# Hybrid SSD decoder on 8 Trainium2 cores: early loads into free tiles, w_in in five wide column blocks, and half of the sample-row work moved one slot later

## The chip, the cores and the metric

The kernel runs as one launch on the 8 cores of one Trainium2 chip. Core b computes prompt sequence b (2048 positions) and 16 of the 128 sample (decode) rows; the cores do not talk to each other. The metric is the device time of the slowest core in microseconds (us).

## What is computed

One layer of a hybrid decoder, for prompts (2048 fresh positions) and for sample rows (one position with stored histories), with shared weights:

```python
hn = rmsnorm(x, norm1_w)
z, xbc, dt_raw, v = split(hn @ w_in)               # w_in is 1024 x 4120: z 1536 | xBC 2048 | dt 24 | v 512
xbc = silu(causal_dwconv(xbc, conv_buf, conv_w, conv_b))       # width 4
y_ssd = ssd_scan(xs, softplus(dt_raw + dt_bias), -exp(a_log), bm, cm, h0)   # 24 heads x 64, chunk 128
y_ssd = grouped_rmsnorm((y_ssd + d_skip * xs) * silu(z))
y_pool = pool_mixer(v, pool_buf, ...)              # trailing means over 2/4/8/16 minus the token, linear map
x = x + concat(y_ssd, y_pool) @ w_out
u = causal_dwconv(rmsnorm(x, norm2_w) @ w_up, ffn_buf, ...)    # width 3
x = x + (silu(gate) * val) @ w_down;  y = rmsnorm(x, final_norm_w)
```

All new states (SSM, conv, pool, FFN conv) are outputs too.

## The kernel before

Everything is a hand-written order of instructions per engine, tied by semaphores. The first part (the mixer) walks through **slots** c = -4 to 16; slot c holds the SSD work of chunk c (128 positions), the output projection of chunk c-2, and the w_in products of the tile of 256 positions that comes next (two slots for each tile: t = c // 2 + 1, so slots -2 and -1 make tile 0). The second part is the FFN, in tiles of 512.

In every slot each engine goes through a fixed list of steps; a step whose chunk or tile does not exist is empty. So an engine that waits for one thing holds back everything behind it. The steps that matter here:

- **TensorE** (PE): `group_mm` (L477) makes one group of 128 w_in columns for a tile, ten groups for each slot, in the order of `CONV_ORDER`: in slot -2 the channel groups 14, 15, 0, 1, 2, 3, 4, 5 and pool groups 0 and 1, in slot -1 the groups 12, 13, 6 to 11 and pool groups 2 and 3. `gate_mm` (L490) makes 512 z columns for one chunk, three times for each slot from slot -1 on. `hn_transpose` (L631) turns the normed rows of chunk c+4, `vector_transpose` (L737) turns the stage of small per-channel vectors, three times one after the other. Projection results alternate between PSUM banks 4 and 5 and wait until ScalarE has read the result before the last.
- **ScalarE** (ACT): `hn_square` (L1089), `rstd`, `hn_scale` (L1108) norm the rows of chunk c+4; `group_tap` (L1029 to L1037) reads each group out of PSUM; `group_silu` (L1052, L1063), `gate_silu` (L1142), the decay exponentials (L1015).
- **VectorE** (DVE): conv taps (L1438), three for each group, in pairs of groups; evictions; and at the head of slot 0 `smp_inputs` (L1679, L1681).
- **GpSimd** (POOL) issues the weight loads with a cast from float32 to bfloat16 (L1865 for the x/B/C/dt/v columns, seven blocks of 256 to 768 columns named in `XB`; L1904 for z, three blocks of 512), and later `load_out` (L1872) at slot 1, after the last sample store.
- **SyncE** (SP) issues the row loads: `xin` (L2049), one single tile for rows of chunks 0, 1, 2, ..., each load after the PE has transposed the chunk before. In slot -4 it also issues the small vectors (L1992), three broadcasts (L2001 to L2003), the conv history (L2005) and the two halves of the pool history (L2007).

The **sample rows** are woven into the same lists by `smp_tensor`, `smp_scalar` and `smp_vector`, which run a piece at a named point of a slot. Before the change: conv history transposes (L772) in slot -2, pool history transposes (L783) at the start of slot -1, then rows of raw values (L795), v (L801), activated values (L813), the pool map (L821) and the z products (L832), all in slot -1, mostly through PSUM banks 0 and 1. ScalarE copies them out (L1239, L1250, L1241, L1255, L1260). VectorE does the sample conv (L1649 to L1657), the windows (L1664 to L1668) and the history copies (L1636, L1641). `smp_group` (L756) runs the w_in products for the 16 sample rows beside each group; in slot -1 all ten stand ahead of the first `group_mm`.

The stored rows sit in parts of the weight tile `WA` that w_out fills later, in `x_tok[1]` (z rows), `zy[1]` (pool histories) and `xres` (conv histories). `x_tok[0]` and `zy[0]` are first written at the end of slot -2 and in slot -1.

Of the kernel before, what the change touches and what calls it, by code (L numbers as in the profile page):

```python
# [61 lines left out]
def build_pass(table):  # L62
# [97 lines left out]
    w_x_in = [signal(f"w_x_in{i}", 16) for i in range(7)]  # L160
    w_z_in = [signal(f"w_z_in{i}", 16) for i in range(3)]
# [56 lines left out]
    xin_ld = signal("xin_ld", 16)  # L218
    xres_ld = signal("xres_ld", 16)
# [67 lines left out]
    XB = [(1792, 2048), (0, 512), (512, 768), (2048, 2328), (1536, 1792), (768, 1536), (2328, 2584)]  # L287
# [117 lines left out]

    def heads(v, n):
        return bc(v.unsqueeze(2), [128, n, P])
# [54 lines left out]
    with nc.Block() as block:  # L462
# [18 lines left out]
        def gate_mm(e, c, b):  # L481
# [4 lines left out]
            if c == -1:  # L486
                e.wait_ge(*w_z_in[b].after())
# [27 lines left out]
        def yoff_mm(e, c, b):  # L515
# [8 lines left out]
            if c == 0 and b < 2:  # L524
                e.wait_ge(*smp_act.after("zs", 2 if b else 1))
# [42 lines left out]
        def state_mm(e, c, jj):  # L568
# [53 lines left out]
        def hn_transpose(e, c, half):  # L622
# [6 lines left out]
            for i in range(4):  # L629
                kc = half * 4 + i  # L630
                m = e.transpose(ps[:, 3 - half, i * 128:(i + 1) * 128], xin[:, kc * 128:(kc + 1) * 128], ident[:])  # L631
# [22 lines left out]
        def small_mm(e, c):  # L654
# [6 lines left out]
            if c == -2:  # L661
                e.wait_ge(*w_x_in[3].after())
# [84 lines left out]
        def smp_group(e, c, i):  # L747
# [4 lines left out]
            if c == -2 and i == 0:  # L752
                e.wait_ge(*smp_dve.after("hn", 1))
            e.wait_ge(*w_x_in[x_block(col)].after())
# [5 lines left out]
        def smp_dt(e):  # L760
            for kc in range(8):
# [3 lines left out]
        def smp_conv_history(e, half):  # L765
            if half == 0:
                e.wait_ge(*stc_ld.after())
                e.wait_ge(*smp_dve.after("dt_bias"))
            else:
                e.wait_ge(*smp_dve.after("stcT", 0))  # L770
            for q in range(8):
                m = e.transpose(ps[:, 1, q * 48:(q + 1) * 48],  # L772
# [3 lines left out]
        def smp_pool_history(e, c):  # L776
            if c == 0:
                e.wait_ge(*stp_ld.total())
                e.wait_ge(*smp_dve.after("stcT", 1))
            else:  # L780
                e.wait_ge(*smp_dve.after("stpT", c - 1))
            for i in range(2):
                m = e.transpose(ps[:, 1, i * 120:(i + 1) * 120], stp_tok[i][:, c * 128:(c + 1) * 128], ident[0:120, 0:120])  # L783
            m.then_inc(*smp_pe.did("stp_tr", c))

        def smp_raw_rows(e, q4):
            if q4 == 0:
                e.wait_ge(*smp_dve.after("stpT", 3))
# [15 lines left out]
        def smp_xbc_rows(e, q4):  # L804
            if q4 == 0:
                e.wait_ge(*smp_act.after("tok_raw", 3))
                e.wait_ge(*smp_act.after("xa"))
            elif q4 == 1:
                e.wait_ge(*smp_act.after("v_tok"))
            else:  # L810
                e.wait_ge(*smp_act.after("tok_xbc", q4 - 2))
            for q in range(4):
                m = e.transpose(ps[0:NS, q4 % 2, q * 128:(q + 1) * 128], xa_s[:, q4 * 4 + q, :], ident[:])  # L813
            m.then_inc(*smp_pe.did("tok_xbc", q4))

        def smp_pool_map(e):
# [3 lines left out]
            for g in range(4):  # L820
                m = e.matmul(ps[:, 0, g * NS:(g + 1) * NS], pw16[:, g, :], mTs[:, g, :])  # L821
            m.then_inc(*smp_pe.did("pool"))

        def smp_gate(e, b):
# [6 lines left out]
            for kc in range(8):  # L831
                m = e.matmul(ps[0:NS, 1 - b % 2, :], hnTs[:, kc, :], w_z_sb[:, kc, b * 512:(b + 1) * 512],  # L832
# [3 lines left out]
        def smp_tensor(e, c, point):  # L836
# [4 lines left out]
            elif c == -3 and point == "end":  # L841
                vector_transpose(e, 2)
            elif c == -2:
# [4 lines left out]
                elif point == "g6":  # L848
                    smp_conv_history(e, 0)
                elif point == "g8":  # L850
                    smp_conv_history(e, 1)
            elif c == -1:
                if point == 0:
                    smp_pool_history(e, 0)
                    for i in range(10):
                        smp_group(e, c, i)
                    smp_pool_history(e, 1)
                elif point == "g0":
                    smp_pool_history(e, 2)
                elif point == "g1":  # L860
                    smp_pool_history(e, 3)
                    smp_raw_rows(e, 0)
                elif point == "g2":
                    smp_raw_rows(e, 1)
                elif point == "g3":
                    smp_raw_rows(e, 2)
                elif point == "z1":
                    smp_raw_rows(e, 3)
                elif point == "g4":
                    smp_v_rows(e)  # L870
                elif point == "g5":
                    smp_xbc_rows(e, 0)
                elif point == "z2":
                    smp_xbc_rows(e, 1)
                elif point == "small":
                    smp_xbc_rows(e, 2)
                elif point == "g6":
                    smp_xbc_rows(e, 3)
                elif point == "g7":
                    smp_pool_map(e)  # L880
                elif point == "g8":
                    smp_gate(e, 0)
                elif point == "cb":
                    smp_gate(e, 1)
                elif point == "end":
# [3 lines left out]
        def _(e):  # L889
# [4 lines left out]
            for c in SLOTS:  # L894
# [4 lines left out]
                yoff_mm(e, c, 1)  # L899
                out_proj(e, c - 2, 0, 5)  # L900
                decay_mm(e, c, 2)
                yadd_mm(e, c, 0)
                ydiag_mm(e, c, 0)
                out_proj(e, c - 2, 5, 9)
# [4 lines left out]
                ydiag_mm(e, c, 1)  # L909
                out_proj(e, c - 2, 9, 13)  # L910
# [4 lines left out]
                ydiag_mm(e, c, 2)  # L915
                smp_tensor(e, c, 1)
# [3 lines left out]
                ydiag_mm(e, c, 3)  # L920
                out_proj(e, c - 2, 17, 22)
# [4 lines left out]
                ydiag_mm(e, c, 5)  # L926
                if c == NCH:
# [5 lines left out]
                smp_tensor(e, c, "g2")  # L933
# [4 lines left out]
                smp_tensor(e, c, "g3")  # L938
# [3 lines left out]
                smp_tensor(e, c, "z1")  # L942
# [1615 lines left out]
```

## Time and profile before

| | us |
|---|---|
| median of 3 runs (1284.36 to 1289.49) | 1285.31 |
| the profiled execution's own time | 1286.61 |
| its span (slowest core, core 7) | 1285.1 |
| spans of the 8 cores | 1254.4 (core 4) to 1285.1 (core 7) |
| PE / DVE / ACT / POOL busy, core 7 | 86% / 69% / 65% / 35% |

The rows of the trace, further below, are of core 7 unless they say otherwise. A timeline row is: start in us, duration in us, engine, line, operation, output<-input, count, and in brackets the idle time ahead of it and what ended it. Engine names with a q are the queue side of that engine (SPq issues transfers). Times of transfers are from issue to landing. PEclk is the granted clock of TensorE as a share of full speed. A row by windows is: the stretch and its length, then PE, PEld, DVE, ACT, POOL busy us with their counts, PEclk, DMA share, GB/s. A row of the DMA queue is: packets, MB, share of the 16 engines' time. A row of transfers ends with KB each and us to landing; a row of groups with busy us, mean ns of one, and idle time before.

### The profile page before, as it was taken

Reading aid. Unit: us, or ns where it says so; the run is one execution under the profiler, and the core shown is the slowest. Engines: PE = TensorE matmul, PEld = TensorE weight load, DVE = VectorE, ACT = ScalarE, POOL = GpSimd, SP = SyncE. Lnnn points to the kernel's source line nnn. Section 1 sums busy time; section 2 is a strip of 40 time slices with the busy share of each in tenths; the row PEclk is TensorE's granted clock in tenths of the full one; section 3 lists DMA queues with packets and bytes.
Section 4 is the critical chain, followed back from the end, with each engine's and each line's share of the span. In section 5 each row is a group of like instructions: output and inputs, shape, how many; then the busy total and the mean of one; then the engine's idle time right before and its main releaser. Section 6 shows DMA issues by size and latency. Waiting matters only on the chain. (4 is left out here: it accounts for less than half of the span.)

```text
span 1285.1 us, 30293 instructions; the slowest of 8 cores (1254.4 to 1285.1 us)
## 1 busy us (share of the span) xinstructions
PE 1100.7 (86%) x8103; PEld 652.8 (51%) x8103; DVE 889.4 (69%) x1687; ACT 839.2 (65%) x1864; POOL 454.9 (35%) x917
## 2 busy tenths in 40 slices
PE   1257878889888898988886699999999999999996
PEld 0145556656666665666664444444444444445542
DVE  0135577888888888888884616973895499358862
ACT  2146777768777776877774526883887488467741
POOL 4100333444454345445442307730651065013300
PEclk9958889999999999999998889999999999999998
DMA  9990155122212122212219928922200400120012
GB/s 114 129 125 20 22 105 109 50 73 79 79 64 84 44 75 76 83 59 83 75 39 187 192 66 172 167 57 96 85 2 17 180 1 2 66 92 34 2 33 94
DMA packets 63786, 100.66 MB, mean 78 GB/s; under 512 B 7969, under 2 KB 45785, under 8 KB 63508
## 3 DMA queue, kind: packets, MB, share of 16 engines
q0 software_dynamic: 28736, 30.07, 17.7%
q1 hardware_dynamic: 34788, 67.58, 15.8%
q8 instruction: 70, 1.15, 0.4%
q10 hardware_dynamic: 96, 1.08, 0.3%
q14 instruction: 96, 0.79, 0.2%
HBM read 104.09 MB, written 25.76 MB: 101 GB/s over the span
## 5 line engine op out<-in xcount | busy, mean ns | idle before, releaser
L2446 PE MATMUL ps<-hnA,WA 128*128 128x512 bf16 x1408 | 309.6, 380 | 5.5 <-DVE hnA L2211 3.1
L2204 DVE SCALAR_TENSOR_TENSOR A<-R,vecB,A 128x512 f32<-128x512 f32 x352 | 243.5, 746 | 34.3 <-ACT A L2350 27.8
L2446 PEld LDWEIGHTS ps<-hnA,WA 128*128 128x128 bf16 x1408 | 136.1, 98 | 168.1 <-issue 8.6
L477 PE MATMUL ps<-hnA,WA 128*128 128x256 bf16 x1280 | 180.0, 288 | 42.8 <-ACT Acc L1037 25.3
L1438 DVE SCALAR_TENSOR_TENSOR Acc<-Rst,vecA,Acc 128x256 f32<-128x256 f32 x384 | 165.4, 492 | 59.1 <-ACT Acc L1037 51.7
L2333 POOL COPY halo<-R 128x2 f32<-128x2 f32 x176 | 84.8, 482 | 277.5 <-ACT R L2349 272.2
L477 PEld LDWEIGHTS ps<-hnA,WA 128*128 128x128 bf16 x1280 | 125.7, 102 | 77.4 <-issue 54.0
L2259 PE MATMUL ps<-w_dn_sb,actT 128*128 128x512 bf16 x704 | 155.4, 379 | 1.8 <-DVE actT L2195 1.8
L2349 ACT ACTIVATE R<-ps 128x512 f32<-128x512 f32 x176 | 105.2, 598 | 53.1 <-PE ps L2446 39.6
L1797 POOL COPY Rst<-halo 128x3 f32<-128x3 f32 x128 | 29.9, 235 | 301.7 <-DVE Acc L1438 285.8
L2350 ACT ACTIVATE A<-ps,vecB 128x512 f32<-128x512 f32 x176 | 136.1, 773 | 0.0
L2259 PEld LDWEIGHTS ps<-w_dn_sb,actT 128*128 128x128 bf16 x704 | 68.6, 98 | 83.7 <-issue 4.7
L1015 ACT ACTIVATE EM<-ps,nacum 128x128 bf16<-128x128 f32 x384 | 110.4, 389 | 1.2 <-PE ps L512 0.9
L618 PE MATMUL ps<-WA,ycatS 128*128 128x512 bf16 x384 | 105.0, 397 | 0.2
L1420 DVE TENSOR_TENSOR EM<-EM,CBsb 128x512 bf16<-128x512 bf16 (+1 forms) x128 | 80.2, 648 | 28.8 <-ACT EM L1015 28.6
L2221 DVE TENSOR_TENSOR WA<-ps,WA 128x512 f32<-128x512 f32 (+1 forms) x34 | 22.9, 689 | 104.3 <-DMA WA<-x2s 58.6
L490 PE MATMUL ps<-WA,hnA 128*128 128x512 bf16 x384 | 94.7, 391 | 0.0
L1034 ACT ACTIVATE Rst<-ps 128x256 f32<-128x256 f32 x128 | 49.0, 383 | 58.6 <-PE ps L477 54.8
L510 PE MATMUL ps<-tri,dtA 128*128 128x128 bf16 x384 | 70.7, 223 | 11.2 <-ACT EM L1015 9.2
L2327 POOL COPY R<-halo 128x2 f32<-128x2 f32 x176 | 79.0, 449 | 1.1 <-POOL halo L2333 0.4
L1063 ACT ACTIVATE xc<-Acc,vecA 128x256 bf16<-128x256 f32 x96 | 44.9, 504 | 42.4 <-DVE Acc L1438 42.3
L511 PE MATMUL ps<-tri,dtA 128*128 128x128 bf16 x384 | 70.7, 223 | 0.0
(253 smaller groups left out, 1968.5 us busy)
## 6 DMA issues: line engine op xcount, KB each, us to landing
WA<-w_up POOLq DMA_DIRECT2D x10, 1024.0 KB, 20.2
xin<-x_p SPq DMA_DIRECT2D x16, 512.0 KB, 4.2
xres<-x_p SPq DMA_DIRECT2D x16, 512.0 KB, 4.9
x2s<-xres SPq DMA_DIRECT2D x16, 512.0 KB, 2.7
WA<-x2s SPq DMA_DIRECT2D x16, 512.0 KB, 4.0
y_p<-WA SPq DMA_DIRECT2D x16, 512.0 KB, 2.7
Hs<-st_ssm SPq DMA_DIRECT2D x48, 128.0 KB, 2.1
ssm_s<-Hs SPq DMA_DIRECT2D x48, 128.0 KB, 1.7
```

The source lines that it names most:

```text
L477: m = e.matmul(ps[:, bank, 0:T1], w_x_sb[:, kc, col:col + 128], hnT[t % 2][:, kc, :], start=kc == 0, stop=kc == 7)
L490: m = e.matmul(ps[:, bank, :], hnT[t % 2][:, kc, j * 128:(j + 1) * 128], w_z_sb[:, kc, b * 512:(b + 1) * 512], start=kc == 0, stop=kc == 7)
L618: m = e.matmul(ps[:, 6 + hh, :], lhs, w_out_sb[:, kc, hh * 512:(hh + 1) * 512], start=kc == 0, stop=kc == 15)
L1015: m = e.activation(EM[(6 * c + k) % 4][:, h % 4, :], ps[:, 2 + k % 2, (h % 4) * 128:(h % 4 + 1) * 128], AF.Exp, bias=nacum[t % 2][:, hj:hj ...
L1420: m = e.tensor_tensor(Mg, Mg, bc(CBsb[:, g, :].unsqueeze(1), [128, hi - lo, 128]), ALU.mult)
L1438: e.scalar_tensor_tensor(Acc[n % 6], Rst[n % 4][:, k:k + T1], cw(k, CONV_ORDER[n % 16]), Acc[n % 6], ALU.mult, ALU.add).then_inc(*conv_dve ...
L2204: e.scalar_tensor_tensor(At(half, fc), Rt(half, fc)[:, k:k + T2], fw(k, cc), At(half, fc), ALU.mult, ALU.add).then_inc(*up_dve.did(t, fc, ...
L2259: m = e.matmul(ps[0:n, b, :], actT[:, fc, j * 128:j * 128 + n] if j < SJ else actS[:, fc, :], w_dn_sb[:, fc, hh * 512:(hh + 1) * 512], sta ...
L2333: e.tensor_copy(halo2[:, cc, :], Rt(half, fc)[:, T2:T2 + 2]).then_inc(*up_pool.did(t, fc, half, "save"))
L2349: e.activation(Rt(half, fc)[:, 2:2 + T2], accp, AF.Copy).then_inc(*up_act.did(t, fc, half, "raw"))
L2350: e.activation(At(half, fc), accp, AF.Identity, scale=fw(2, cc), bias=fb(cc)).then_inc(*up_act.did(t, fc, half, "tap"))
L2446: m = e.matmul(ps[:, 2 * half + fc % 2, :].rearrange("p (a b) -> p a b", a=2), w_up_of(kc, cc), hnA[:, :, kc, :], start=kc == 0, stop=kc == 7)
```

## The change

It gives the rows of chunks 1 and 2 tiles of their own (`x_tok[0]` and `zy[0]`, still free then) and loads them, with the conv and pool histories, as the very first instructions of ScalarE's queue. SP then loads rows 384 to 511 (chunk 3) into `xin` in slot -3, after chunk 0 has been transposed, and none in slots -2 and -1. w_in comes in three blocks (1048, 768, 768 columns) plus two z blocks of 768; the three z products wait for block 0, 1, 1. All history transposes and copies move to the end of slot -3, through banks 0 and 1 in turn. The raw sample rows move later within slot -1. The activated rows, the pool map, the z products, the windows and `smp_inputs` move from slot -1 (and the head of slot 0) into slot 0, in banks 6 and 7.

```diff
-    w_x_in = [signal(f"w_x_in{i}", 16) for i in range(7)]
-    w_z_in = [signal(f"w_z_in{i}", 16) for i in range(3)]
+    w_x_in = [signal(f"w_x_in{i}", 16) for i in range(3)]
+    w_z_in = [signal(f"w_z_in{i}", 16) for i in range(2)]
-    XB = [(1792, 2048), (0, 512), (512, 768), (2048, 2328), (1536, 1792), (768, 1536), (2328, 2584)]
+    XB = [(1536, 2584), (0, 768), (768, 1536)]
+    xrow = {1: x_tok[0][:].rearrange("p j c -> p (j c)").bitcast(F32)[:, 0:D], 2: zy[0][:, 0:D]}
+    def rows_of(c):
+        return xrow.get(c, xin)
...
         def gate_mm(e, c, b):
-                e.wait_ge(*w_z_in[b].after())
+                e.wait_ge(*w_z_in[min(b, 1)].after())
...
         def yoff_mm(e, c, b):
             if c == 0 and b < 2:
-                e.wait_ge(*smp_act.after("zs", 2 if b else 1))
+                e.wait_ge(*smp_act.after("v_tok" if b else "tok_raw", *(() if b else (3,))))
...
         def state_mm(e, c, jj):
+            if c == 0:
+                e.wait_ge(*smp_act.after("zs", 1 + jj))
...
         def smp_xbc_rows(e, q4):
             if q4 == 0:
-                e.wait_ge(*smp_act.after("tok_raw", 3))
                 e.wait_ge(*smp_act.after("xa"))
+                e.wait_ge(*chan_act.after(0, "tok", 1))
+                e.wait_ge(*chan_dve.after(0, "Bz"))
             elif q4 == 1:
-                e.wait_ge(*smp_act.after("v_tok"))
+                e.wait_ge(*chan_act.after(0, "tok", 2))
+                e.wait_ge(*cb_act.after(0))
...
             elif c == -3 and point == "end":          # smp_tensor
+                for half in range(2):
+                    smp_conv_history(e, half)
+                for q in range(4):
+                    smp_pool_history(e, q)
                 vector_transpose(e, 2)
...
             elif c == -1:                             # smp_tensor: raw rows at g5, z2, small, g6; v rows at g7
+            elif c == 0:
+                yoff1: smp_xbc_rows 0; d0: 1; g0: 2; d1: 3; d2: smp_pool_map
+                g1: smp_gate 0; d3: smp_gate 1; d5: smp_gate 2
...
             if t == 0 and q == 0:                     # chan_tok
+                e.wait_ge(*hn_tr.after(1, 1))
...
             e.wait_ge(*(xrow_ld[c - 1].after() if c in xrow else xin_ld.after(c)))   # hn_square
...
             elif c == 0:                              # smp_scalar
+                e1: smp_decay; head, e2, t0, e3: smp_rows tok_xbc 0 to 3
+                t1: smp_pool_scale; table (after silu_table): smp_gate_silu 0, 1, 2
...
         @block.scalar
+            e.dma_start(out=xrow[1], in_=x_p[128:256, :]).then_inc(*xrow_ld[0].did())
+            e.dma_start(out=stc_tok, in_=st_conv.rearrange("b k c -> (b k) c")).then_inc(*stc_ld.did())
+            for q in range(2):
+                e.dma_start(out=stp_tok[q], in_=stp_flat[q * 120:(q + 1) * 120, :]).then_inc(*stp_ld.did(q))
+            e.dma_start(out=xrow[2], in_=x_p[256:384, :]).then_inc(*xrow_ld[1].did())
             e.wait_ge(*const_dve.after("eps"))
...
             elif c == -3 and point == "end":          # smp_vector
+                smp_conv_history2 0, 1; smp_pool_history2 0 to 3
...
             elif c == -1 and point == "c23":
+                smp_conv(e)
             elif c == 0 and point == "head":
+                smp_windows(e)
+            elif c == 0 and point == "c23":
                 smp_inputs(e)
...
-            for b in range(3):
-                e.dma_start(out=w_z_sb[:, :, b * 512:(b + 1) * 512],
+            for b in range(2):
+                e.dma_start(out=w_z_sb[:, :, b * 768:(b + 1) * 768],
...
         @block.sync
-                if is_normed(c + 4):
-                    wait(e, hn_tr, c + 3, 1)
+                n = 3 if c == -3 else c + 4
+                if is_normed(n) and c not in (-2, -1):
+                    wait(e, hn_tr, 0 if n == 3 else n - 1, 1)
```

The lines of the form "point: piece" stand for `elif point == ...` branches with one call each.

## Rows read from the trace of the kernel before

**Rows 1.** First PE instruction of slot 0 on core 4.
```profile
116.68 0.23 PE L510 MATMUL ps<-tri,dtA 128*128 128x128 bf16 x1
```
**Rows 2.** Windows to slot -3, -2, -1, 0; last ACT's first half of slot 0.
```profile
0.00:51.28 51.28, 5.95 (x35) 5.11 (x36) 4.52 (x15) 9.77 (x17) 19.64 (x38) 1.00 1.00 124
51.28:95.75 44.47, 23.68 (x208) 17.99 (x209) 15.61 (x31) 14.75 (x32) 3.88 (x16) 0.64 0.96 123
95.75:140.31 44.56, 34.59 (x287) 22.56 (x285) 23.71 (x63) 25.98 (x62) 5.65 (x16) 0.83 0.07 20
140.31:173.40 33.09, 27.11 (x283) 19.66 (x283) 20.61 (x48) 26.90 (x70) 9.05 (x19) 0.95 0.17 35
141.07:155.45 14.38, 9.84 (x146) 7.94 (x144) 8.56 (x17) 14.10 (x42) 4.71 (x3) 1.00 0.23 34
```
**Rows 3.** Waits of 0:141 us: waiter <- releaser, total, times, longest.
```profile
PE ps L477 <- ACT Acc L1037: 15.2, 1, 15.2
ACT CBsb L1180 <- PE ps L698: 2.0, 1, 2.0
```
**Rows 4.** Timeline: vector transposes, last w_in issue, chunk 2's norm, three ACT points.
```profile
16.46 0.42 PE L737 MATMUL ps<-ident,stage_v 112*128 112x112 f32 x1 [16.46 <-DMA stage_v<-pool_scale]
29.98 0.38 PE L737 MATMUL ps<-ident,stage_v 88*128 88x88 f32 x1 [6.35 <-DMA stage_v<-ffn_conv_w]
39.12 0.87 POOL L1904 DMA_DIRECT2D WA<-w_in  x1 [5.77 <-issue]
50.02 0.35 PE L737 MATMUL ps<-ident,stage_v 88*128 88x88 f32 x1
69.47 1.06 ACT L1089 ACTIVATE junk<-xin 128x1024 bf16<-128x1024 f32 x1 [15.48 <-DMA xin<-x_p]
98.72 0.38 ACT L1225 ACTIVATE ycatS<-ps 128x256 f32<-128x256 f32 x1 [2.02 <-PE ps L756]
113.08 0.60 ACT L1142 ACTIVATE zy<-ps 128x512 f32<-128x512 f32 x1 [5.17 <-PE ps L490]
141.07 1.28 ACT L991 ACT_TABLE_LOAD   x1
```
**Rows 5.** Transfers: xin over the span, xin of chunk 2, last w_in block.
```profile
xin<-x_p SPq DMA_DIRECT2D x16, 512.0 KB, 4.2
xin<-x_p SPq DMA_DIRECT2D x1, 512.0 KB, 19.0
WA<-w_in POOLq DMA_DIRECT2D x1, 1024.0 KB, 59.1
```
**Rows 6.** GpSimd's DMA queue in 0:100, 50:70, 70:92, 178:206 us.
```profile
q0 software_dynamic: 10976, 8.57, 83.5%
q0 software_dynamic: 1857, 1.71, 96.6%
q0 software_dynamic: 2867, 2.51, 89.3%
q0 software_dynamic: 2110, 4.19, 94.9%
```
**Rows 7.** Groups of 80:141 us: busy, mean ns, idle before.
```profile
L832 PE MATMUL ps<-WA,hnTs 128*16 128x512 bf16 x24 | 5.7, 379 | 0.9 <-ACT x_tok L1260 0.9
L813 PE MATMUL ps<-ident,ycatP 128*16 128x128 f32 x16 | 2.8, 307 | 2.0 <-ACT WA L1241 2.0
L1241 ACT ACTIVATE WA<-ps 16x512 f32<-16x512 f32 x4 | 2.3, 570 | 0.0
L1260 ACT ACTIVATE x_tok<-ps 16x512 f32<-16x512 f32 x3 | 1.7, 576 | 0.9 <-PE ps L832 0.9
L1255 ACT ACTIVATE ycatTs<-ps,vecA 128x16 bf16<-128x16 f32 x4 | 0.8, 288 | 0.0
L1679 DVE TENSOR_TENSOR WA<-WA,dt_s 16x1536 f32<-16x1536 f32 x1 | 1.7, 1741 | 0.0
L772 PE MATMUL ps<-ident,WA 48*128 48x48 f32 x16 | 2.1, 306 | 2.1 <-DVE dt_s L1632 2.1
```

More of the change, by code:

```diff
@@ L218, in build_pass @@
     xin_ld = signal("xin_ld", 16)
+    xrow_ld = [signal(f"xrow_ld{i}", 16) for i in range(2)]
     xres_ld = signal("xres_ld", 16)
@@ L630, in hn_transpose @@
                 kc = half * 4 + i
-                m = e.transpose(ps[:, 3 - half, i * 128:(i + 1) * 128], xin[:, kc * 128:(kc + 1) * 128], ident[:])
+                m = e.transpose(ps[:, 3 - half, i * 128:(i + 1) * 128], rows_of(c)[:, kc * 128:(kc + 1) * 128], ident[:])
             m.then_inc(*hn_tr.did(c, half))
@@ L661, in small_mm @@
             if c == -2:
-                e.wait_ge(*w_x_in[3].after())
+                e.wait_ge(*w_x_in[0].after())
                 e.wait_ge(*const_dve.after("vec", 2))
@@ L753, in smp_group @@
                 e.wait_ge(*smp_dve.after("hn", 1))
+                e.wait_ge(*smp_dve.after("stpT", 2))
             e.wait_ge(*w_x_in[x_block(col)].after())
@@ L760, in smp_dt @@
         def smp_dt(e):
+            e.wait_ge(*smp_dve.after("stpT", 3))
             for kc in range(8):
@@ L767, in smp_conv_history @@
                 e.wait_ge(*stc_ld.after())
-                e.wait_ge(*smp_dve.after("dt_bias"))
-            else:
-                e.wait_ge(*smp_dve.after("stcT", 0))
+            e.wait_ge(*smp_dve.after("hn", half))
             for q in range(8):
-                m = e.transpose(ps[:, 1, q * 48:(q + 1) * 48],
+                m = e.transpose(ps[:, half, q * 48:(q + 1) * 48],
                                 stc_tok[:, (half * 8 + q) * 128:(half * 8 + q + 1) * 128], ident[0:48, 0:48])
@@ L787, in smp_raw_rows @@
             if q4 == 0:
-                e.wait_ge(*smp_dve.after("stpT", 3))
+                e.wait_ge(*smp_dve.after("dt_bias"))
                 e.wait_ge(*smp_act.after("Rs"))
@@ new lines, in smp_tensor @@
+                elif point == "g5":
+                    smp_raw_rows(e, 0)
+                elif point == "z2":
+                    smp_raw_rows(e, 1)
+                elif point == "small":
+                    smp_raw_rows(e, 2)
+                elif point == "g6":
+                    smp_raw_rows(e, 3)
+                elif point == "g7":
+                    smp_v_rows(e)
+            elif c == 0:
+                if point == "yoff1":
+                    smp_xbc_rows(e, 0)
+                elif point == "d0":
+                    smp_xbc_rows(e, 1)
+                elif point == "g0":
+                    smp_xbc_rows(e, 2)
+                elif point == "d1":
+                    smp_xbc_rows(e, 3)
+                elif point == "d2":
+                    smp_pool_map(e)
+                elif point == "g1":
@@ L882, in smp_tensor @@
                     smp_gate(e, 0)
-                elif point == "cb":
+                elif point == "d3":
                     smp_gate(e, 1)
-                elif point == "end":
+                elif point == "d5":
                     smp_gate(e, 2)
@@ L1071, in chan_tok @@
             wait(e, ssd_pool, 2 * t - 3, "xw")
-            if t == 1 and q == 0:
+            if t == 0 and q == 0:
+                e.wait_ge(*hn_tr.after(1, 1))
+            elif t == 1 and q == 0:
                 e.wait_ge(*z_st.after())
@@ L1080, in hn_square @@
                 return
-            e.wait_ge(*xin_ld.after(c))
+            e.wait_ge(*(xrow_ld[c - 1].after() if c in xrow else xin_ld.after(c)))
             wait(e, norm_act, c - 1, "sq")
@@ L1139, in gate_silu @@
             wait(e, y_tr, c - 1, b)
-            if c == 0 and b == 0:
+            if c == -1 and b == 0:
+                e.wait_ge(*hn_tr.after(2, 1))
+            elif c == 0 and b == 0:
                 e.wait_ge(*smp_dve.after("mTs", 3))
@@ L1339, in _ @@
                 silu_table(e, c)
+                smp_scalar(e, c, "table")
                 if c % 2:
@@ L1695, in smp_vector @@
             elif c == -3 and point == "end":
+                for half in range(2):
+                    smp_conv_history2(e, half)
+                for q in range(4):
+                    smp_pool_history2(e, q)
                 vector_copy(e, 2)
@@ L1892, in _ @@
                    allow_small_or_imprecise_dtypes=True).then_inc(*const_made.did("invc"))
-            for i in range(2, 7):
-                load_x(e, i)
+            load_x(e, 1)
+            load_x(e, 2)
             e.memset(halo[:], 0.0).then_inc(*init_pool.did("halo"))
@@ L2004, in smp_sync @@
                 load_vectors(e, 1)
-                e.dma_start(out=stc_tok, in_=st_conv.rearrange("b k c -> (b k) c")).then_inc(*stc_ld.did())
-                for q in range(2):
-                    e.dma_start(out=stp_tok[q], in_=stp_flat[q * 120:(q + 1) * 120, :]).then_inc(*stp_ld.did(q))
             elif c == -3:
```

143 lines of the change are left out of this document (49 added, 94 removed).

## Prediction, before the changed kernel was run

> **What bounds the kernel now.** I read the spans of the cores first. The eight cores do the same work, yet the fastest ends at 1254.4 us and the slowest, core 7, at 1285.1. Then I looked where they part. Slot 0, the first with decay matmuls, begins at 116.7 us on core 4 [rows 1] and at 140.3 on core 7 [rows 2]. From there to the end core 4 takes 1137.7 us and core 7 takes 1144.8. So 23.6 of the 30.7 us between them are lost before slot 0, and what the lead-in gives on the slowest core should come through nearly whole. The metric is core 7's lead-in.
>
> The table by slot shows that lead-in in three stretches [rows 2]. Up to 51.3 us PE is busy for 6 us; then slot -2 takes 44.5 us with PE busy for 24 at a granted clock of 0.64; slot -1 takes 44.6 us. The DMA share is 1.00 and 0.96 in the first two and 0.07 in the third. It looks like a kernel bound by its weight load, but the waits say something narrower. The longest wait of PE in slot -2 is 15.2 us for ScalarE [rows 3], and ScalarE at that time stands 15.5 us in front of the norm of chunk 2, for a row load of 0.5 MB [rows 4]. That load takes 19.0 us beside the weight stream, and 4.2 is the median over the span [rows 5]. No group product waits for a block of w_in. In slot -1 the pool history goes back and forth between PE and VectorE through one bank ahead of the first z product, and ScalarE waits 5.2 us for that product [rows 4].
>
> **The change part by part,** for core 7, against the profiled execution's 1286.6 us, which stands 1.3 above the median of 1285.3.
>
> Start of slot -2, now 51.3. Four things must be there. Rows of chunk 1 now go out in the first microsecond instead of behind the histories on one SP queue. Block 0 has 1048 columns, 2.15 MB as bfloat16. The weight queue needs 83.5 us of all engines for 8.57 MB (0.13 of it pool weights), 9.7 us for each MB; in 70 to 92 us, where most pieces are 1 KB, it is 0.893 x 22 / 2.51 = 7.8; for w_out's 2 KB pieces 0.949 x 28 / 4.19 = 6.3; in 50 to 70 us it is 0.966 x 20 / 1.71 = 11.3 [rows 6]. Pieces of 1.5 and 2.1 KB lie between the second and the third, but the lead-in is crowded, so I take 7.8 and keep 6.3 and 11.3 as bounds. Block 0 is then in after about 4 + 17 + 9 us for rows and histories beside it = 30. The third is new on the path: the vector transposes are a chain, each load waiting for the transpose before it. They ran at 16.5, 30.0 and 50.0 [rows 4]; one hop took 13.5, so the third could run at 43.5. The last are the history transposes, moved in front of it on PE: 24 small ones, some 4.6 us with their copies, which fit ahead of the third hop if the histories are in by 35. I take 46; 36 if the hops shrink, 51 if the third stays where it is. Gain 5.
>
> Slot -2, 44.5 us long. Away go the 15.2 us, provided that chunk 2's rows are in, and the conv history: 2.1 us of PE and 2.1 of waiting [rows 7]. That leaves 25.1, so slot -1 begins at 71.
>
> Slot -1, through ScalarE's hand-over points. It began its sample copies 3.0 us into the slot, at 98.7; 0.4 of that goes with the history pair ahead, so 73.7 now. It was free for the first z gate 9.2 us later and then idled 5.2 [rows 4]. PE's z product now follows the first two groups directly, with no history in between, and is ready in time, so that gate starts at 83. From that gate to slot 0 ScalarE took 141.1 - 113.1 = 28.0 us. Work of 2.3 + 0.8 + 1.7 = 4.8 leaves [rows 7], and with it four waits for PE, 5.7 in all and none longer than 2.0 [rows 3], since they stand behind the 5.7 us of z products and the 2.8 us of row transposes. Remains 17.5. The sample conv (about 4.3 us of VectorE) moves from a place where it was covered into the middle of the conv pairs, but the windows (3.7) leave that place, so this is even. Slot 0 begins for ScalarE at 100.4 instead of 141.1: 40.7 us earlier. The second z product is wanted at about 87. The last weights landed at 39.1 + 59.1 = 98.2 [rows 4, 5]; the stream shortens by 83.5 - 66 = 17, so they land at 81. If they cost 6.3 it is 68, if 11.3 it is about 110.
>
> Slot 0 gets what left. ScalarE runs almost without a gap in the first half of it, 14.1 busy of 14.4 us [rows 2], so its 4.8 us are fully exposed, and I add 1 for the third z product, which waits for the copy of the first. VectorE gets the two scalings of the sample rows, 1.7 us each [rows 7], between conv pairs where nothing hides them: 3.5. Together 9. Least 3, if VectorE's part hides behind ScalarE's; most 17, if PE's 8.8, ScalarE's 4.8 and VectorE's 3.5 stand in line.
>
> Queues. ScalarE issues five transfers first, 2 to 9 us; the cover is that nothing of chunk 0 is transposed before 16.5 [rows 4]. SP loses three issues. POOL issues five w_in transfers instead of ten and no longer stands at the ring for the last (39.1 [rows 4]); nothing waited for it. The store of the z rows is awaited by ScalarE at the end of slot 0 and the w_out load by the last sample store: both come about 15 us or more after their data, in a slot that has grown too, so I cost them at nothing; uncovered, each costs its lateness one for one.
>
> Sum: -40.7 + 9 = -31.7, thus 1254.9, and 1.3 less for the median: **1254**.
>
> **Rivals.**
> *The rows come late again.* Rows of chunk 2 are now the last of five transfers on one ring, 1.9 MB, beside a stream of wider pieces. For: 0.5 MB took 19.0 us while weights streamed [rows 5]. Against: they are issued 45 us earlier. With a landing at L, ScalarE needs the 26.3 us that it took from chunk 2's norm to the end of slot -2, less 4.2, and 29.3 for slot -1: slot 0 at L + 51.4. L of 50 costs nothing; L of 65 gives slot 0 at 116.4, so -24.7 + 9: about 1270.
> The Trainium skill (DMA: Bandwidth & Descriptors, Queues, rings and completion order) says that an engine takes turns between queues by packets of some 9 to 17 descriptors, which would make each turn dearer with wide pieces; the 19.0 us beside 4.2 agree with a load that waits for turns.
> *Width buys nothing.* In 50 to 70 us pieces of mixed width were no cheaper than narrow ones (11.3 against 9.7 [rows 6]). The stream then still ends at 98, the second z product waits there, and from it to slot 0 remain 24.1 us less 11.3 of moved products, transposes and their waits: 111. That is -29 + 9: 1265.
> The Trainium skill (the same page, Specifications) puts the least size for full rate at 512 B, which the old blocks just met; by that rule this rival is the outcome. The cost for each MB falling to 6.3 at 2 KB speaks against it.
> *The moved work takes most of it back.* Slot 0 grows by 17, the upper bound above, and rows come at 66 to 77: 1279 to 1290, for half of its chance less than a measurable gain.
> *Slower.* The place is ScalarE's norm of chunk 2 in slot -2, with everything behind it. If the ring starves until the stream is done, and the stream costs the 11.3 of 50 to 70 us, L is near 99: slot 0 at 150, +10 + 9: 1304. It decides from L = 82 on.
>
> **How the numbers follow.** Forecast case 0.57 (1240 to 1263); late rows 0.20 (1258 to 1276); width buys nothing 0.12 (1262 to 1268); most taken back 0.06; slower 0.05. Range 1241 to 1273: below it is a start of slot -2 at 36 with slot 0 growing by 3, above it the last two cases and the end of the second. What a measurement here can tell from no change is 0.5%, 6.4 us. Faster by more than that: 0.57 + 0.20 + 0.12 + 0.03 = 0.92; same 0.03; slower 0.05.
>
> **What would show it.** Right: PE's first group at 43 to 48, no wait of ScalarE for rows of chunk 2, the last w_in block in at about 81, slot 0 from about 100 on core 7, a slot 0 of about 42 us, and 1138 to 1145 us plus that growth behind its start on every core. Wrong: a wait of ScalarE for rows in slot -2 beyond 50 us; a z product waiting for weights near 98; a wait for the histories holding slot -3; slot 0 longer than 50; or cores whose later part has grown by other than the 9 us.

## The result, and the profile after the change

The changed kernel takes 1276.16 us (median of 4 runs, 1275.84 to 1279.96) beside 1285.07 for the kernel before on the same chip: a ratio of 0.993, 95% interval 0.990 to 0.996. It is faster, by 9 us where 31 were forecast, and lies outside the stated range of 1241 to 1273. The profiled execution took 1276.43.

The spans of the eight cores:

```profile
core 0: 1266.3 us, clock 0.964
core 1: 1266.1 us, clock 0.968
core 2: 1266.3 us, clock 0.962
core 3: 1272.1 us, clock 0.962
core 4: 1259.5 us, clock 0.964
core 5: 1274.9 us, clock 0.960
core 6: 1259.5 us, clock 0.973
core 7: 1272.3 us, clock 0.966
```

Before, the fastest core ended at 1254.4 and the slowest at 1285.1; now 1259.5 and 1274.9. Core 7 gained 12.8 us, core 4 lost 5.1, and core 5 is now last in this execution (in the three others it is core 6, 3 and 7, at 1274.3 to 1278.4). The change made the cores alike more than it made them fast. The windows of core 7 (columns as in [rows 2]), for the time up to slot -2, slot -2, slot -1 and slot 0:

```profile
0.00:47.02 47.02, 10.21 (x60) 7.81 (x61) 7.11 (x19) 9.78 (x17) 15.20 (x33) 1.00 1.00 140
47.02:74.00 26.98, 18.54 (x213) 14.89 (x210) 15.02 (x31) 15.03 (x33) 3.93 (x16) 0.81 1.05 90
74.00:119.85 45.85, 24.23 (x217) 16.94 (x218) 16.02 (x43) 20.59 (x48) 2.68 (x13) 0.78 0.68 78
119.85:162.00 42.15, 34.47 (x327) 22.92 (x325) 27.60 (x65) 32.12 (x84) 12.54 (x22) 0.96 0.14 31
```

Against [rows 2]: the first stretch fell from 51.3 to 47.0 us and slot -2 from 44.5 to 27.0, near the forecast 46 and 25.1. Slot -1 should have taken 29 and takes 45.9, with a DMA share of 0.68 where it was 0.07: the weight stream now reaches into it. Slot 0 grew from 33.1 to 42.2. The points of that lead-in on core 7's timeline (PE, and ScalarE's norm of chunk 2):

```profile
46.45 0.38 PE L746 MATMUL ps<-ident,stage_v 88*128 88x88 f32 x1 [7.49 <-DMA stage_v<-ffn_conv_b]
47.02 1.86 PE L484 MATMUL ps<-hnA,WA 128*128 128x256 bf16 x8
49.61 1.06 ACT L1096 ACTIVATE junk<-zy 128x1024 bf16<-128x1024 f32 x1
53.83 0.36 PE L766 MATMUL ps<-hnTs,WA 128*128 128x16 bf16 x8 [3.20 <-DMA WA<-w_in]
...
80.27 3.57 PE L484 MATMUL ps<-hnA,WA 128*128 128x256 bf16 x16
97.53 3.57 PE L497 MATMUL ps<-WA,hnA 128*128 128x512 bf16 x8 [13.69 <-DMA WA<-w_in]
104.89 1.89 PE L497 MATMUL ps<-WA,hnA 128*128 128x512 bf16 x8 [1.75 <-DMA WA<-w_in]
119.85 0.22 PE L517 MATMUL ps<-tri,dtA 128*128 128x128 bf16 x1
```

The norm of chunk 2 follows at once, where it stood 15.5 us before [rows 4]. The first two groups of slot -1 are done at 83.8, and there the first z product was to run; it waits 13.7 us for its weights. Core 7's weight queue in 0 to 100, 50 to 70 and 70 to 92 us, and its transfers up to 110 us:

```profile
q0 software_dynamic: 5258, 8.26, 87.5%
...
q0 software_dynamic: 1171, 1.77, 104.6%
...
q0 software_dynamic: 1317, 1.94, 104.3%
```
```profile
WA<-w_in POOLq DMA_DIRECT2D x4, 1536.0 KB, 77.2
WA<-w_in POOLq DMA_DIRECT2D x1, 2096.0 KB, 38.0
...
zy<-x_p ACTq DMA_DIRECT2D x1, 512.0 KB, 20.1
```

Half as many packets carry the same bytes and cost no less: 87.5 / 8.26 = 10.6 us for each MB, against 83.5 / 8.57 = 9.7 in [rows 6]. The rows of chunk 2 took 20.1 us beside the stream, but issued at the start they are long in.

In most executions of the experiments below one die ran at a lower granted clock, so their total times are set side by side only within one chip, and "the steadier die" stands for the median, over the executions in which its clock held, of the slowest core of the other die.

### The profile page after: what moved, and what is told of

Same layout as the page of the kernel before. It is cut to its first block and busy times, and to the rows that moved or that the text cites. A ratio compares the mean times of both kernels' runs of the same rounds, so it can differ in the third digit from the quotient of the medians.

```text
span 1274.9 us, 30294 instructions; the slowest of 8 cores (1259.5 to 1274.9 us)
## 1 busy us (share of the span) xinstructions
PE 1103.6 (87%) x8103; PEld 654.9 (51%) x8103; DVE 892.1 (70%) x1687; ACT 839.3 (66%) x1864; POOL 450.5 (35%) x912
## 5 line engine op out<-in xcount | busy, mean ns | idle before, releaser
L2264 PEld LDWEIGHTS ps<-w_dn_sb,actT 128*128 128x128 bf16 x704 | 68.6, 98 | 83.8 <-issue 4.7
L497 PE MATMUL ps<-WA,hnA 128*128 128x512 bf16 x384 | 93.4, 388 | 13.5 <-DMA WA<-w_in 13.5
L517 PE MATMUL ps<-tri,dtA 128*128 128x128 bf16 x384 | 71.9, 225 | 10.3 <-ACT EM L1020 8.4
```

The lines of the kernel that those rows point to most:

```text
L497: m = e.matmul(ps[:, bank, :], hnT[t % 2][:, kc, j * 128:(j + 1) * 128], w_z_sb[:, kc, b * 512:(b + 1) * 512], start=kc == 0, stop=kc == 7)
L2264: m = e.matmul(ps[0:n, b, :], actT[:, fc, j * 128:j * 128 + n] if j < SJ else actS[:, fc, :], w_dn_sb[:, fc, hh * 512:(hh + 1) * 512], sta ...
```

## The experiments

Three numbers are read from each trace, as the least, the mean and the most of the eight cores: when the last w_in packet ended ("stream end"), the packet time of the stream in us of all 16 engines for each MB of bf16 ("price"), and the first decay matmul ("slot 0"). e1 to e8 ran on one chip, e9 to e12 on a second, e13 to e18 on a third; the first two lines are of the runs above. Each trace is of one execution. The changed kernel was traced three times, and the mean of slot 0 came out at 116.9, 112.2 and 114.4; so a difference of less than some 4 us between two single traces shows little.

| | stream end | price | slot 0 |
|---|---|---|---|
| before | 81.4 / 92.3 / 98.4 | 8.3 / 9.2 / 9.9 | 116.7 / 128.6 / 140.3 |
| changed | 98.6 / 101.4 / 104.3 | 9.0 / 9.6 / 10.4 | 113.9 / 116.9 / 119.9 |
| e1 narrow | 83.8 / 93.4 / 101.8 | 8.3 / 9.2 / 10.0 | 92.7 / 105.4 / 114.1 |
| e2 wide alone | 99.0 / 102.3 / 105.4 | 9.1 / 9.7 / 10.4 | 136.0 / 138.9 / 140.6 |
| e3 no z load | 63.5 / 66.8 / 70.0 | 8.5 / 9.2 / 9.8 | 99.3 / 103.3 / 107.4 |
| e4 late z | 95.4 / 99.1 / 102.1 | 8.7 / 9.3 / 10.0 | 106.7 / 110.8 / 115.7 |
| e5 changed | 91.3 / 96.9 / 101.4 | 8.3 / 9.2 / 10.1 | 107.4 / 112.2 / 115.8 |
| e6 1024 columns | 96.2 / 100.4 / 103.6 | 9.0 / 9.4 / 9.8 | 114.2 / 116.5 / 119.8 |
| e7 narrow, late z | 81.7 / 92.9 / 101.4 | 8.3 / 9.2 / 9.9 | 93.9 / 107.1 / 114.9 |
| e8 early loads alone | 92.2 / 97.1 / 103.3 | 9.1 / 9.6 / 10.2 | 113.2 / 119.0 / 125.2 |
| e9 w_up rows | 67.1 / 69.6 / 72.2 | 6.6 / 6.7 / 6.8 | 86.5 / 90.7 / 95.9 |
| e10 w_up rows, narrow | 72.9 / 76.0 / 80.5 | 7.5 / 7.8 / 8.2 | 82.2 / 87.3 / 93.7 |
| e11 narrow | 90.8 / 96.0 / 100.0 | 8.8 / 9.4 / 9.9 | 103.3 / 108.9 / 113.5 |
| e12 narrow, late z | 87.8 / 96.0 / 99.9 | 8.8 / 9.4 / 10.0 | 100.8 / 108.5 / 116.3 |
| e13 w_up + 32 bytes | 68.8 / 70.5 / 72.4 | 6.6 / 6.7 / 6.8 | 86.2 / 90.2 / 95.0 |
| e14 w_up + 64 bytes | 68.6 / 70.5 / 72.2 | 6.6 / 6.8 / 6.8 | 88.3 / 90.3 / 95.7 |
| e15 changed | 94.8 / 98.8 / 102.2 | 8.5 / 9.3 / 10.0 | 110.1 / 114.4 / 118.5 |
| e16 narrow, late z | 85.1 / 94.2 / 99.2 | 8.3 / 9.3 / 9.9 | 95.8 / 107.2 / 113.2 |
| e17 w_up at w_in's pitch | 76.1 / 79.8 / 85.0 | 7.2 / 7.5 / 7.8 | 93.0 / 95.9 / 100.1 |
| e18 w_in at 16384 bytes | 70.6 / 72.0 / 73.2 | 6.7 / 6.8 / 7.0 | 88.9 / 92.9 / 95.7 |

### Which part does what: e1, e2, e3, e8

**e1, the changed kernel with the old narrow blocks.**

```diff
-    XB = [(1536, 2584), (0, 768), (768, 1536)]
+    XB = [(1792, 2048), (0, 512), (512, 768), (2048, 2328), (1536, 1792), (768, 1536), (2328, 2584)]
-            for b in range(2):
+            for b in range(3):      # z blocks of 512, a wait for each
```

> The changed kernel with w_in again in its ten narrower blocks (seven of 256 to 768 columns, three z blocks of 512), all else as changed. Theory A (the stream's time is set by its bytes and by what all cores draw at once, not by the width of a piece): the last w_in block lands within 4 us of the changed kernel's 100 to 104, the first z product starts some 5 us earlier because it waits for 512 columns instead of 768, time 1270 to 1277. Theory B (wide pieces made the stream slower): last block at 80 to 98 as in the kernel before, slot 0 begins 8 us or more earlier, time 1262 to 1270. Theory C (wide pieces are cheaper and something else slowed the stream): last block at 110 or later, time 1280 or more.

**e2, the kernel before with the wide blocks alone** (the three XB blocks and two z blocks of 768).

> The kernel before with only the blocks widened. Theory A: last w_in block as before, 80 to 98 depending on the core; the first group waits longer for its first block (1048 instead of 256 columns) but is behind the rows of chunk 1 anyway; time 1282 to 1290. Theory B: last block at 95 to 104 on all cores, and products wait for weights; time 1288 to 1298. Theory C: the stream ends 10 us or more earlier, time 1275 to 1283.

**e3, the changed kernel with no z load.**

```diff
-                e.dma_start(out=w_z_sb[:, :, b * 768:(b + 1) * 768],
-                            in_=w_in_v[:, :, b * 768:(b + 1) * 768]).then_inc(*w_z_in[b].did())
+                e.memset(w_z_sb[:, 4 * b:4 * b + 4, :], 0.01).then_inc(*w_z_in[b].did())
```

> The changed kernel without the z columns of w_in: they are filled with a constant by GpSimd instead of loaded, so z, the gate and all that follows are not the reference's. It takes away the wait of the z products, which I hold for the whole of the miss. If so, slot 0 begins at 100 +-4 on core 7 (changed: 119.9), and the time is 20 us under the changed kernel's, 1255 to 1260. If another wait steps in its place (rival: ScalarE or VectorE need slot -1 at its old length), slot 0 begins at 110 or later and the time is 1266 or more.

**e8, the kernel before with the early rows and histories alone** (the five issues of ScalarE, `xrow`, and SP's skip of slots -2 and -1).

> The kernel before with only the early loads: rows of chunks 1 and 2 and the histories first on ScalarE's queue, blocks and sample work as before. It keeps the narrow stream and drops the 15 us stall. Slot -2 starts at about 47, slot 0 at 115 to 122 where it was 140 (the history transposes and the sample work still in slots -2 and -1), slot 0 is 33 us long as before and not 42; time 1264 to 1272. Rival (the sample move carries its weight): 1274 or more, behind the changed kernel with narrow blocks.

e3 is the test of the forecast's chain. Core 7's z products and slot 0 in it:

```profile
76.96 1.89 PE L497 MATMUL ps<-WA,hnA 128*128 128x512 bf16 x8 [0.23 <-ACT Acc L1042]
86.39 2.91 PE L497 MATMUL ps<-WA,hnA 128*128 128x512 bf16 x8
91.98 1.89 PE L497 MATMUL ps<-WA,hnA 128*128 128x512 bf16 x8
102.74 0.22 PE L517 MATMUL ps<-tri,dtA 128*128 128x128 bf16 x1
```

With the z weights out of the way slot 0 begins at 102.7 on core 7 and at 103.3 in the mean, 8.9 before the changed kernel's on the same chip (e5); the forecast for PE was 140.3 - 40.7 = 99.6. In e5 the z products of a core wait for their weights 8.2 us in the mean (1.6 to 16.3), so the wait accounts for the gain. It is not the only place where the stream holds PE. In e5 core 7 loses most of its time earlier, at the second block in slot -2, and then waits little for z:

```profile
62.02 0.36 PE L766 MATMUL ps<-hnTs,WA 128*128 128x16 bf16 x8 [12.08 <-DMA WA<-w_in]
...
91.88 3.57 PE L497 MATMUL ps<-WA,hnA 128*128 128x512 bf16 x8 [1.23 <-DMA WA<-w_in]
```

All eight cores wait for that second block, 2.8 to 7.6 us in the first trace of the changed kernel and 2.1 to 14.4 in e5. e3's total was forecast 20 us under the changed kernel's, at 1255 to 1260; on the steadier die it is 1262.2, 12.2 under e5.

e1 has slot 0 6.8 us before e5 in the mean. Its stream ends 3.5 earlier, at the same 9.2 us for each MB, and its first z product asks for only 512 columns; which of the two gives more was not separated. On the steadier die e1 takes 1267.8, the changed kernel (e5) 1274.4, e2 1287.3 and the kernel before 1284.6. Width by itself has nothing to show for it: e2 ends its stream 10 us later in the mean than the kernel before does in the trace above, and starts slot 0 10.3 later. That trace is of another chip, though, and the two totals of one chip lie within each other's spread. On the slowest core slot 0 begins as before (140.6 and 140.3); it is the fast cores that lost.

e8 has nothing but the early loads and takes 1270.9 on the steadier die, no more than the whole change: its slot 0 is later than e5's (119.0 and 112.2 in the mean), and it has no sample work to pay back (from there to the end the four cores of that die take 1142.7 us in the mean, and 1148.7 in e5). So on that die the early loads are worth 13.7 us of 1284.6, the moved work 3.1 more (e8 to e1), and the wide blocks take 6.6 back (e1 to e5). Of the moved work little is left because it mostly changes its place: from e8 to e1 slot 0 begins 9.7 us earlier on these four cores and what follows takes 6.1 longer.

e8 shows one more thing. Its first weight packet starts at 7.1 to 7.8 us, and so it does in the changed kernel (7.1 to 8.3); in the kernel before and in e2 it is 4.0 to 4.5. The early loads take the engines first, and the stream starts 3.2 to 3.5 us later in the mean.

### Where the z products stand, and other widths: e4 to e7

**e4, all three z products and their reads behind the eighth group of slot -1.**

```diff
-        for what, i in (("g", 0), ("g", 1), ("z", 0), ("g", 2), ...
+        late = [("g", i) for i in range(8)] + [("z", b) for b in range(3)] + [("g", 8), ("g", 9)]
+        for what, i in late if c == -1 else (
```

> The changed kernel with the three z products and their reads of slot -1 moved behind that slot's eighth group, so that the groups run while the z columns are still on their way. If the in-order wait for z weights is the cost, PE works through what it stood waiting for and only the load's end at 104 remains: slot 0 at 108 to 112, time 1265 to 1270. If the stream's end alone sets it, 1272 to 1276. Rival: the new order costs ScalarE, which then reads z right ahead of slot 0: 1276 or more.

**e5, the changed kernel unaltered**, as the measure on this chip.

> The changed kernel itself once more, beside the runs below on the same chip, as their yardstick. Stream end 98 to 105 us on every core, slot 0 from 113 to 120 and 42 us long, ratio to the kernel before 0.990 to 0.996.

**e6, blocks of 512 and 1024 columns.**

```diff
-    XB = [(1536, 2584), (0, 768), (768, 1536)]
+    XB = [(1536, 2584), (0, 512), (512, 1536)]
+                lo, hi = ((0, 512), (512, 1536))[b]      # z blocks
```

> The changed kernel with blocks of 512 and 1024 columns in place of 768 (x 1048, 512, 1024; z 512, 1024), so still five transfers. Theory B1 (any piece wider than about 1 KB is dear in the crowded lead-in): last w_in block at 98 or later as in the changed kernel, time within 4 us of it. Theory B2 (it is the 1.5 KB pieces, and 2 KB pieces would go as w_out's do, 6.3 us for each MB): last block at 90 or earlier on most cores, time 5 to 10 us under the changed kernel's.

**e7, the edits of e1 and e4 together.**

> The changed kernel with both mends at once: ten narrower w_in blocks and the three z products behind the eighth group of slot -1. The two address the same wait, so they should not add up in full: slot 0 at 92 to 112 by core, mean 3 to 8 us before that of the narrow blocks alone, time 1262 to 1268, and under both kernels. If z late costs ScalarE time right ahead of slot 0, no earlier than the narrow blocks alone.

e4 has slot 0 1.4 us before e5, and on the steadier die 1271.2 against 1274.4. That is the way one would expect if groups that need no z weights fill part of the wait, but both differences are within the scatter, and the 4 us and more that were expected did not come. e6 asks only 512 columns for the first z product, but its last transfer of 1024 columns makes the second z product wait as well (3.3 to 4.5 us on six of the eight cores). Its slot 0 is at 116.5, inside the scatter of the changed kernel, and on the steadier die it takes 1275.9 against 1274.4: still wider gains nothing, and whether it costs is not shown. e7 is no earlier at slot 0 than e1 (107.1 and 105.4), where 3 to 8 us were expected, and takes 1269.2 against 1267.8: when the weights come in narrow blocks, little is left for the late order to cover.

None of these kernels loads the z columns earlier in the stream, in front of the x columns of the later groups; that way round the wait was not tried.

### What the stream's price hangs on: e9, e10, e13, e14, e17, e18

I had taken 7.8 us for each MB, the price of one stretch of w_in's stream, because w_out's 2 KB pieces cost even less, 6.3 [rows 6]. Either w_out's place in time was special or w_in is. These kernels read other weights, or w_in's memory in another shape, with the same number of bytes and blocks.

**e9, the first 4120 columns of w_up in place of w_in** (rows 22528 bytes apart). **e10, the same with e1's narrow blocks.**

```diff
-    w_in_v = w_in.rearrange("(k p) c -> p k c", p=128)
+    w_in_v = w_up_v
```

> The changed kernel with its five wide weight transfers taken from the first 4120 columns of w_up instead of from w_in, so every product with w_in is another and the outputs that hang on it are not the reference's. The bytes and widths are the same; only the pitch of the rows differs, 22528 bytes (a multiple of 512) for 16480 (not one of 64). Theory P (the lead-in's dear pieces are dear because each w_in row starts off such a boundary, as w_out's do not): 6.3 to 7.5 us for each MB, last block at 85 or earlier. Theory Q (they are dear because the cores all draw at once at the start): 9 to 10.4 and last block at 95 to 104, as before.

> The same source w_up with the ten narrower blocks; outputs again not the reference's. Theory P: with rows on the boundary the wide blocks win, so this ends 4 us or more behind the wide ones. Theory Q: within 8 us before the wide ones, as with w_in (means 94 against 100).

**e13 and e14, w_up's columns from 8 on and from 16 on**, 32 and 64 bytes further.

```diff
+    w_in_v = w_up_v[:, :, 8:8 + INC]        # e14: 16
```

> As the run with w_up's rows in wide blocks, but columns 8 to 4127 of w_up, so that every row of every block starts 32 bytes behind a multiple of 256. Outputs are again not the reference's. Theory P1 (the start of a row counts): back to 8.5 us or more for each MB, stream end 90 or later, time 1268 or more. Theory P2 (the tensor or its pitch counts, not the start): 6.6 to 7 us for each MB, end at 72, time 1258 to 1264.

> The same with columns 16 to 4135: rows start 64 bytes behind a multiple of 256. Outputs not the reference's. If the step that counts is 64 bytes, this goes as w_up unshifted (6.6 to 7 us for each MB). If it is larger than 64 bytes, it goes as the shift by 32 bytes. P2: no change either way.

**e17, w_up's memory read as rows of 4120 numbers**, the 16480 bytes of w_in. **e18, w_in's memory read as rows of 4096**, 16384 bytes, with the x columns taken 24 further left.

```diff
+    w_in_v = w_up.rearrange("r c -> (r c)")[0:D * INC].rearrange("(k p c) -> p k c", p=128, c=INC)       # e17
+    w_in_v = w_in.rearrange("r c -> (r c)")[0:D * 4096].rearrange("(k p c) -> p k c", p=128, c=4096)     # e18
```

> The changed kernel with its wide weight transfers from the first 4.2 million elements of w_up, taken as rows of 4120, so another tensor at w_in's own pitch of 16480 bytes. Outputs not the reference's. Pitch theory: 9 us or more for each MB, stream end 95 or later on most cores. Place theory: 6.6 to 6.9 and an end at 72, as with w_up's own rows.

> The changed kernel with its wide weight transfers from w_in's own memory, but taken as rows of 4096 elements (16384 bytes), x, B, C, dt and v columns 24 further left to fit. Outputs not the reference's. Pitch theory: cheaper than 8 us for each MB if the odd pitch was the cause (a pitch that is a power of two could be as dear in its own way: then 9 or more with e17 dear too). Place theory: 9 us or more for each MB, with e17 cheap.

These kernels compute with other numbers, so their streams are compared first, and their total times are rougher evidence. Core 7's weight queue in 0 to 100 us, in e9, e10, e17 and e18 in turn:

```profile
q0 software_dynamic: 5776, 8.57, 57.1%
```
```profile
q0 software_dynamic: 10976, 8.57, 66.2%
```
```profile
q0 software_dynamic: 5776, 8.57, 63.4%
```
```profile
q0 software_dynamic: 5776, 8.57, 58.7%
```

The bytes are the same in all four. With w_up's rows the wide stream costs 57.1 / 8.57 = 6.7 us for each MB, which is w_out's class, and the narrow one 66.2 / 8.57 = 7.7: width is worth 1.0 there. With w_in's rows it is worth nothing. A start 32 or 64 bytes further changes next to nothing (58.7 and 57.6% on core 7, beside 57.1). The Trainium skill (DMA: Bandwidth & Descriptors, How a descriptor splits into AXI transactions) says that for a piece which does not start on a multiple of 256 bytes the first transaction starts at the multiple below, and the bytes in front are fetched and not used. By that rule e13 and e14 would pay a little. The three shares leave room for no more than 3%, and not for the 40% that w_in costs above w_up.

e18 reads w_in's own memory and costs 6.8: the place of the tensor is not the cause either. e17 gives w_up the pitch of w_in, and 0.8 of the 2.6 us between 6.7 (e13) and 9.3 (e15), all on one chip, comes with it. So the pitch of 16480 bytes is in it, and alone doesn't make the whole. Why the same pitch costs 7.5 in one tensor and 9.2 to 9.6 in the other these runs don't settle.

One thing more is in the traces. The price of w_in's stream is not even in time. Core 7's weight queue in 70 to 80 and in 80 to 85 us of the changed kernel, and in 50 to 60 us of e9:

```profile
q0 software_dynamic: 431, 0.65, 102.8%
...
q0 software_dynamic: 443, 0.67, 104.3%
...
q0 software_dynamic: 1041, 1.58, 107.2%
```

With the same pieces at the same pitch it is 15.8 us for each MB in the first stretch and 7.8 in the second; e9 has 6.8. The eight cores rise and fall together: their mean is 14.7 in 15 to 20 us, 7.1 in 35 to 40, 13.2 in 50 to 60 and 7.3 in 80 to 85, with the same ups and downs, if smaller, in e15 (14.0, 7.2, 9.7 and 6.9), while in e9 it stays between 6.0 and 7.1 from 10 to 70 us. So the dear price belongs to certain parts of w_in's stream and not to all of it. That all cores then read the same rows at the same time would fit; how the rows of eight cores fall in the memory, and what one core alone would pay, was not tried.

e9 also shows what the forecast was worth with a cheap stream (6.7 us for each MB; it had 7.8). Its slot 0 begins at 90.7 in the mean and slot -2 at 35.8 on core 7, the 36 that I had kept as the lower end; it takes 1261.98 where the kernel before takes 1298.98 on that chip: 37 us. e18 has 1274.8 against 1306.4, 32, but that is one execution of the kernel before (seven others on that chip have a median of 1311.3). Note e10: its stream ends 6 us later than e9's, yet slot 0 comes 3 us earlier and the total is 1254.8 (two runs), 7 below e9. Even where width is cheaper, blocks of the size in which they are used were worth more here.

### Is there a better version: e11, e12, e15, e16

**e11 is e1 and e12 is e7 once more**, on the chip of e9; **e15 (the changed kernel) and e16 (e7)** run side by side on another.

> The changed kernel with the ten narrower blocks, once more beside the next run. Ratio to the kernel before 0.985 to 0.989 if the chip is undisturbed.

> Narrow blocks and z products late, once more. On the undisturbed die it had the lowest mean over the cores (1257 against 1260) and not the lowest slowest core (1269 against 1268), so I expect the two within 4 us of each other, and both 8 us or more under the changed kernel's 0.993.

> The changed kernel as yardstick for the next run: 0.990 to 0.996 of the kernel before.

> Narrow blocks and late z products: 0.982 to 0.991 of the kernel before and 5 us or more under the changed kernel of this call. If it is within 2 us of the changed kernel, the narrow stream's earlier end is not what the slowest core waits for.

e12 has a ratio of 0.986 (0.982 to 0.991) to the kernel before; the changed kernel had 0.993 (0.990 to 0.996), on another chip. Side by side e16 takes 1293.9 and e15 1300.7, 6.8 us less, with slot 0 7.2 us earlier in the mean. That difference stands on one die only. On the steadier die the mean of the cores is 1259.1 against 1263.4, but its slowest core is the same (1269.2 and 1269.9). e11 and e12 can't be told apart (1287.1 and 1284.3). The early loads with the old narrow blocks are what pays. The moved work adds some 3 us to that on the steadier die of the one chip where it was tried (1270.9 for e8, 1267.8 for e1, and their executions overlap), and the late z nothing that these runs can show.

## Why the prediction missed

**What bounds the kernel.** Half right. That slot 0's start is what sets the slow cores was right: core 7 gained 20.5 us there (140.3 to 119.8), of 40.7 forecast. But the forecast treated core 7 alone. What had set the cores apart was the rows: before, ScalarE's norm of chunk 2 ran at 69.5 on core 7 and at 51.3 on core 4. With the rows early on every core, what holds all of them is the stream's end. Core 4 had its slot 0 at 116.7 and has it at 113.9 now, less than the growth of slot 0, so it lost 5.1 us. The mean over cores went from 128.6 to 116.9. That no group product waits for a block of w_in, as read from the kernel before, no longer holds: all eight cores now wait for the second block.

**Start of slot -2** 46: it is 47.0, and the third vector transpose at 46.5 is the last thing it waits for, as said. **Rows of chunk 2**: no wait, as forecast; the late rows did not come. **Slot -1's start** 71: 74.0. One of the 3 us comes with slot -2's start, and a wait for the second block (3.2 at 53.8) covers the rest, the first sign of the dear stream.

**The price of the stream is the step that failed.** I took 7.8 us for each MB and let the last weights land at 81. It is 9.6 (9.0 to 10.4 by core, core 7 the dearest), they landed at 98.6 to 104.3, and the first z product of core 7 waited 13.7 us and the second 1.8 where the forecast had none: 15.4 of the 20.2 us by which PE's slot 0 (119.8) missed 99.6. Another 3.0 are slot -1's late start. e3 takes the z weights away and finds 102.7. The 7.8 was the price of one stretch, 70 to 92 us, and the step took it for the whole stream on the strength of w_out's 2 KB pieces. Those were near in size only, and in the changed kernel the same stretch costs 1.043 x 22 / 1.94 = 11.8. The row to go by was the stream's own 9.7 [rows 6]: it leaves the end at 98, as the rival below did, and the later start of the stream makes that about 101, where the runs have 101.4 in the mean and 104.3 on core 7. That start was the silent part of the step: that the early loads move the stream back by some 3.4 us was not in the sum. That width buys nothing with w_in's rows is shown by the runs (9.2 to 9.7 us for each MB wide, 9.2 to 9.6 narrow); what makes these rows dear stays open.

**The rival "width buys nothing"** named this mechanism and had 0.12. It was right in kind and too mild in place: it had only the second z product wait, at 98, slot 0 at 111, and 1262 to 1268 for the whole. A block of 768 columns lets nobody start before all of it is in, so the *first* product waited to 97.5. By the Trainium skill's rule for the least size at full rate (DMA: Bandwidth & Descriptors, Specifications: 512 bytes) this rival was the outcome, and with w_in's rows the runs agree; with w_up's rows width did buy 1.0 us for each MB, though the narrow pieces met that size as well.

**Slot 0's growth** 9: it is 42.2 - 33.1 = 9.1 on core 7. **Behind slot 0** core 7 takes 1152.5 instead of 1144.8, 7.7 more: slot 0's 9.1, less 2.1 in slot 1 (41.4 to 39.3), and 0.7 further on. The mean of the cores grew by 7.9, but core 5's by 13.2 (1143.0 to 1156.2), outside the forecast's 1147 to 1154, while core 6's did not grow at all (1145.0 and 1144.2). Part of this is chance, since another core is last in each execution; what else grew on core 5 is not explained here.

**The sum** for core 7: -20.5 + 7.7 = -12.8, and the metric moved to core 5, 2.6 us behind it: 1285.1 to 1274.9.

## What to carry to other kernels

Price a transfer by its own whole stream, not by its cheapest stretch and not by another tensor: pieces of equal size from another tensor cost a third less here. When blocks are merged, ask what the first user of each block will wait for: fewer and larger transfers delay the first byte that can be used, even where the stream as a whole gets cheaper. And forecast the core that is next slowest too: a stall that hits some cores more than others hides the bound that all of them share.

## What the runs showed of the hardware

The same 8.57 MB, in the same wide pieces, cost core 7 between 57.1 us of all engines (e9) and some 90 (the changed kernel, by its 10.5 us for each MB). Which memory was read, and at what distance of the rows, decides it. In the mean of the cores a MB costs 6.7 us in w_up's memory at 22528 bytes and 7.5 at 16480, and 6.8 in w_in's memory at 16384 and 9.2 to 9.6 at 16480. Read at 16384 bytes, w_in's memory was in some 27 us earlier (72.0 against 98.8 in the mean of the cores, e18 and e15, on one chip). That is a test and not yet a layout: a row of 4120 numbers does not fit into 16384 bytes. A w_in padded to a wider pitch is the thing to try, and was not run.
